# Two transformer blocks in one kernel: the first attention's merge, a weight unit's high half, the output tiles' PSUM banks and a low half stand in another order

## The edit

It does four things at the end of the first attention. For each step of the last two gates, 0.75 steps of `merge(0)` are taken and not 0.5, so its two multiplications and its transposes come one to three steps sooner in the list, among the gate steps, and the transposes stand ahead of the pooled output. In the second unit of gate 3, `take` asks for one unit ahead and not two, so the high half-steps of one more unit (the second of gate 1) come in the list after the two tanh of gate 3 and no longer before them. The counter of the bank ring is moved from 10 to 12, so the output tiles begin at bank 0. The output tiles no longer ask for outstanding low halves after each tile; those are made when a later step asks for their unit.

```diff
     def wide(self, key, j, K=8, bank=None, evac=False):
         uses = [(bank or self.big)((key, j, i)) for i in range(2)]
         for k0 in range(0, K, 4):
-            u = self.take(key)
+            last_gate = key == "gate" and j == 3 and k0 == K - 4
+            u = self.take(key, more=1 if last_gate else 2)
             for i in range(2):
...
-                self.lows()
+                if key != "out":
+                    self.lows()
                 if i == 1:
                     self.done(use.full if last else None)
                     self.ahead(self.n_done + 2)
...
-        fill = self.chain(self.pool_branch(), self.gates(0), self.weaved(self.gates(1), self.merge(0, self.xbank), 0.5))
+        fill = self.chain(self.pool_branch(), self.gates(0), self.weaved(self.gates(1), self.merge(0, self.xbank), 0.75))
         self.weave(self.attention(4, 8), fill, ATTN_RATIO[1])
         self.step("load_grow")
         self.step("warm")
         last = self.merge(1, self.small)
         for _ in range(3):
             next(last)
+        self.rings["big"] += -self.rings["big"] % 4
         out = self.given("out", self.tiles("out", 8))
```

## The program it belongs to

```python
def first_block(x, ...):
    h = rmsnorm(x, norm_attn_g[l])
    u = h @ w_in[l]                                 # 1024 -> 5632
    u_q, u_k, u_v, u_pool, u_gate = jnp.split(u, splits, axis=-1)
    ...
    a = diff_attention(q, k, v, positions, lam, subln_g[l], lam_init)   # 8 heads, 2 x 128 query rows
    p = multiscale_pool(u_pool, w_pool[l], pool_scale[l])
    gates = jax.nn.sigmoid(u_gate.reshape(B, S, N_BRANCHES, D_MODEL))
    merged = gates[:, :, 0] * a + gates[:, :, 1] * p
    x = x + (merged @ w_out[l])
    h2 = rmsnorm(x, norm_mlp_g[l])
    z = jnp.square(jax.nn.relu(h2 @ w_up[l]))
    x = x + (z @ w_down[l])
    return rmsnorm(x, final_norm_g)

def reference(...):
    return second_block(first_block(...), mem_2, ...)
    # sparse attention, gated linear attention, cross attention to a memory, convolutional FFN
```

## Baseline

| what | value |
|---|---|
| median of 3 runs | 837.97 us (837.96 to 838.54) |
| profiled execution: its time, its span | 838.11 us, 836.3 us |
| busy, share of the span | PE 98%, DVE 72%, ACT 54%, POOL 12% |
| chain that ended last | PE 90%, DVE 5%, ACT 3%, DMA 1% |
| granted TensorE clock | 0.996 |
| 140 to 175 us, PE busy by stretches of 5 us | 4.93, 4.24, 5.00, 5.00, 4.03, 5.00, 4.96 us |

### Profiler output for the unedited kernel

The page is one execution under the profiler, slowest core; times in us unless marked ns, Lnnn a source line. Parts: engine busy times, 40 slices in busy tenths (PEclk is TensorE's granted clock), DMA queues, the critical chain, the costliest instruction groups (busy, mean ns, idle before and its releaser), DMA issues.

```text
span 836.3 us, 13102 instructions
## 1 busy us (share of the span) xinstructions
PE 819.2 (98%) x5363; PEld 731.9 (88%) x5363; DVE 598.8 (72%) x946; ACT 455.6 (54%) x801; POOL 96.4 (12%) x106
## 2 busy tenths in 40 slices
PE   6999999999999999999999999999999999999997
PEld 5878887789999888889998799999888999999885
DVE  5878767877666745567579766856768699999744
ACT  6656566545554634454485646652577655544433
POOL 4100000000000000000400000000000455555100
PEclk9999999999999999999999999999999999999999
DMA  9854634455655555465865433335643555565551
GB/s 325 229 169 139 229 117 154 166 161 188 217 193 187 172 194 201 151 206 152 255 187 172 133 111 105 101 101 172 207 152 101 167 186 194 164 198 181 185 188 50
DMA packets 85403, 143.47 MB, mean 172 GB/s; under 512 B 5042, under 2 KB 43216, under 8 KB 85344
## 3 DMA queue, kind: packets, MB, share of 16 engines
q1 hardware_dynamic: 83024, 137.11, 50.4%
q0 software_dynamic: 2160, 5.46, 2.2%
q10 hardware_dynamic: 160, 0.07, 0.0%
HBM read 141.05 MB, written 1.05 MB: 170 GB/s over the span
## 4 chain that ended last, share of the span: by engine, by line
PE 90%; DVE 5%; ACT 3%; DMA 1%; issue 0%; SPq 0%; DVEq 0%; ACTq 0%
PE PS L1266 87%; PE PS L1275 3%; DVE low_r L2338 1%; ACT WK_f L1844 1%; DMA low_f<-in_w_in_dram 1%; ACT high L1847 1%; DVE AR_f L2346 1%; DVE HTl_r L2338 0%; DVE X L2338 0%; ACT HTh L1847 0%; DVE HTl_f L2338 0%; DVE WK_f L2342 0%; DVE X L2346 0%; DVE WK_f L2338 0%; DVE st L2600 0%
## 5 line engine op out<-in xcount | busy, mean ns | idle before, releaser
L2338 DVE TENSOR_TENSOR low_r<-low_f,high 128x1024 fp32r<-128x1024 f32 (+2 forms) x255 | 325.4, 1319 | 82.2 <-ACT high L1847 81.9
L1847 ACT ACTIVATE high<-low_f 128x1024 fp32r<-128x1024 f32 (+1 forms) x263 | 257.2, 1027 | 74.2 <-DMA low_f<-in_w_down_dram 35.1
L1266 PE MATMUL PS<-HTh,high 128*128 128x256 f32 x872 | 249.0, 286 | 0.0
L1266 PE MATMUL PS<-HTl_r,high 128*128 128x256 f32 x872 | 246.6, 283 | 0.0
L1266 PE MATMUL PS<-HTh,low_r 128*128 128x256 f32 x840 | 237.6, 283 | 0.0
L1266 PE MATMUL PS<-high,AR_r 128*128 128x512 f32 (+1 forms) x656 | 193.5, 376 | 1.0 <-DVE AR_f L2346 1.0
L1266 PEld LDWEIGHTS PS<-HTh,high 128*128 128x128 f32 x872 | 166.5, 191 | 1.3 <-issue 1.0
L1266 PEld LDWEIGHTS PS<-HTl_r,high 128*128 128x128 f32 x872 | 166.6, 191 | 0.1
L1266 PEld LDWEIGHTS PS<-HTh,low_r 128*128 128x128 f32 x840 | 160.5, 191 | 0.0
L1266 PEld LDWEIGHTS PS<-high,AR_r 128*128 128x128 f32 (+1 forms) x656 | 116.6, 180 | 25.3 <-DVE AR_f L2346 1.2
L1266 PE MATMUL PS<-low_r,AR_r 128*128 128x512 f32 (+1 forms) x328 | 121.1, 373 | 0.0
(11 more groups left out here) (183 smaller groups left out, 852.0 us busy)
## 6 DMA issues: line engine op xcount, KB each, us to landing
low_f<-in_w_in_dram SPq DMA_DIRECT2D x40, 1024.0 KB, 5.2
low_f<-in_w_up_dram SPq DMA_DIRECT2D x38, 1024.0 KB, 5.2
low_f<-in_w_down_dram SPq DMA_DIRECT2D x27, 1024.0 KB, 4.9
low_f<-in_w_out_dram SPq DMA_DIRECT2D x8, 1024.0 KB, 5.1
low_f<-in_w_xkv_dram SPq DMA_DIRECT2D x4, 1024.0 KB, 5.4
low_f<-in_w_branch_gla_dram SPq DMA_DIRECT2D x2, 1024.0 KB, 5.1
low_f<-in_w_branch_nsa_dram SPq DMA_DIRECT2D x2, 1024.0 KB, 5.0
low_f<-in_w_xq_dram SPq DMA_DIRECT2D x2, 1024.0 KB, 5.3
```

The costliest lines, as they stand in the source:

```text
L1266: return nc.tensor.matmul(o, l, r, start=start, stop=stop, skip_group_check=True)
L1847: return nc.scalar.activation(o, i, ACT.Copy, bias=0.0, scale=1.0)
L2338: return nc.vector.tensor_tensor(o, a, b, op)
```

## Expected

The prediction took TensorE to bound the kernel, standing still for little more than three places. Their waits, 0.83 + 0.97 + 0.28 = 2.08 us, were expected to go and nearly all stay won: 836.0 us, range 835.5 to 837.3 us.

## Measured

New time over old: 0.9965, so close to no change.

The changed kernel takes 835.14 us (median of 5 runs, 834.82 to 836.22) against 837.97 us before (median of 5, 837.54 to 839.66). The ratio is 0.9965 with a 95% interval from 0.9954 to 0.9975: faster, by 2.8 us. The profiled executions have spans of 833.0 and 836.3 us.

The account below looks back on a forecast made before the run.

Parts of the forecast that it names:

- the wait for gate 3's tanh: First of three summed places, before gate 1: TensorE waits for the bank this tanh must read; 0.83 us, expected to go.
- the wait ahead of the first output tile: Second of three summed places: 0.97 us, ending with the pooled output's read of bank 2; expected to go.
- the hidden wait inside a matmul pair: Third of three summed places: a pair takes 0.90 us, its neighbours 0.62; 0.28 us waiting for low parts, expected to go.
- everything after follows TensorE: Later stages, transfers included: slots come free as TensorE reads them, so nearly all the gain stays, giving 836.0 us.
- the second weight unit of gate 1 would come late: Strongest way to a slower kernel: halves reach TensorE late by up to 1.99 + 2.3 us, giving 840.2; slower 0.05.
- the sum 0.83 + 0.97 + 0.28 = 2.08 us: TensorE's waits before gate 1, before the first output tile and in a matmul pair, added as the most to gain.
- the new banks alone: At the first output tile: without the earlier merge, they bring 0.4 us less than the whole 0.97 us.
- the order of the low half: At the slow matmul pair: low parts stand behind four low halves, 4.62 us; two now come later, winning 0.28 us.

## Afterwards

### Why the prediction found the mechanism and sized it too small

**The main cause.** The kernel became faster by 2.83 us (837.97 to 835.14, ratio 0.9965, interval 0.9954 to 0.9975) because three waits of TensorE between 143 and 187 us vanished; the trace shows 2.67 us less in that stretch (43.03 to 40.36) and 465.35 against 465.37 us for the work behind it. The part that carries most is the earlier merge (0.75 of its steps per gate step and not 0.5): with it alone left out, 1.69 of the 2.67 us are lost. Before, the output projection had to wait for a chain behind the last attention product: VectorE's copy of it, ScalarE's squares, ScalarE's rounding of the transposed merged rows, VectorE's subtraction (after 1.18 us of idle time), and then VectorE's read of the pooled output. The earlier merge puts the rounding and the subtraction ahead of the copy; they are done at 157.85 us, and the output starts at 159.00 with no wait. Leaving out the later high half alone loses 1.11 us, the bank turn 0.39, the low half's order 0.11. These add up to more than 2.67, as parts that depend on each other do.

**Right: which waits go, and that the gain stays.** The prediction named the wait for gate 3's tanh, the wait ahead of the first output tile and the hidden wait inside a matmul pair, and all three are gone. It said that everything after follows TensorE, and the work between the up projection and the second FFN is as long as it was to 0.02 us. It feared that the second weight unit of gate 1 would come late. That did not happen: its low halves run from 148.65 us, and TensorE begins the unit at 150.55 with no idle time shown.

**Wrong: the sizes in the sum 0.83 + 0.97 + 0.28 = 2.08 us.** The prediction held this sum for the most that the change can bring, and its range from 835.5 to 837.3 us around 836.0 us missed the measured 835.14. The interval of the runs, 2.1 to 3.9 us, comes close to 2.08; that the sum was too small is clear from the trace. The idle times of the profile were taken as what each wait costs. They count from the modelled end of the matmul before, but with no wait the next matmul starts before that end: the eight attention matmuls are recorded with 1.05 us, and the gate's first matmul starts 0.80 us after the first of them once nothing holds it. So the first wait cost 1.88 - 0.80 = 1.08 us where 0.83 were shown. At the output, four transposes recorded with 0.60 us let the next matmul start 0.35 us after them elsewhere in the changed kernel (137.50 to 137.85); by that, an estimate, the wait was 161.89 - 160.32 - 0.35 = 1.22 us where 0.97 were shown. Between gate 1's first matmul and the first output matmul 1.34 us were won in all, but 0.08 of them are lost again at once: the first output matmul now stands right behind the pooled product, and the next one starts 0.41 us after it and not 0.33. The last 0.04 was not traced to a cause. The third wait was read from durations of neighbouring pairs and not from an idle time, and came out near its 0.28: the rest of the way to the up projection is 0.25 us shorter (25.02 to 24.77), or 0.33 counted from the second output matmul. 1.08 + 1.34 + 0.25 = 2.67.

The Trainium skill, "Perfetto Trace Analysis", section "Identifying the Most-Contended Engine", says that matmul busy time is a poor measure of how close a kernel is to its limit, because pipelined matmuls look smaller in the trace. That they are pipelined the trace confirms, but here the records look longer and not smaller: 1.05 us recorded, 0.80 from start to start.

**Wrong in part: the waits as separate terms.** The prediction added the waits up as if each were won by itself. The sum worked only because all four parts came together. With the later high half alone gate 1 starts 1.07 us sooner, and 0.92 of them come back as a longer wait at the output (0.97 to 1.93 us shown); the kernel stays at a ratio of 1.0004 (0.9995 to 1.0014). The prediction said that the new banks alone would bring 0.4 us less than the whole of the second wait, so still a gain; with the bank turn alone the output does start 0.50 us sooner after gate 1, but the way from there to the up projection is 0.52 longer. In both cases VectorE reaches the work that TensorE needs next hardly sooner, by 0.14 us at the output with the later high half and not at all at the matmul pair with the new banks. And the prediction gave the third wait to the order of the low half. That order left out costs only 0.11 us, because with the earlier merge VectorE starts these subtractions 11.15 us after the output's start and not 11.29; with the merge late and the other three parts kept, the way from the output to the up projection is 24.69 us, so there the order does it. Either of the two takes away most of this wait.

What the earlier merge does at the output is not a matter of a shorter pause on VectorE. In the changed kernel one of its multiplications does stand where VectorE is idle for 1.58 us without it. But with the high half left ahead of the tanh VectorE keeps the pause of 0.84 us that it had before the change, no multiplication fills it, and the way from gate 1's first matmul to the first output matmul is still 14.81 us (16.13 before, 14.79 with all four parts). What the kernels without the second wait share is that the rounding and the subtraction stand ahead of the copy. Whether the filled pause is needed besides when the high half comes later was not tried by itself.

### What to carry to other kernels

Price a wait of TensorE from start to start, against the same pair of instructions where nothing waits, and not by the idle time shown, which was 0.25 us too small at two places here. When several waits in a row end on one helping engine, ask first whether the work that the last of them needs comes sooner on that engine: if not, a wait removed upstream comes back downstream. Such parts must be tried together, since two of them alone won 0.13 and -0.02 us and all four 2.67. The Trainium skill, "Perfetto Trace Analysis", section "Optimization Strategy", advises finding what blocks each gap of the limiting engine and making those dependencies start sooner; the trace agrees: with the merge late the first low part that the output needs is done at 161.14 us, and the output starts at 161.29 after a gap of 1.42 us; with the merge early it is done at 153.87, and the output starts at 159.00 without a gap.

### What the runs showed of the hardware that was not expected

A wait can be there with hardly an idle time to show for it: in the changed kernel with the output's first tile left on its old bank, the next matmul after the pooled product started 1.99 us after the product's start and not 1.55, yet the product is recorded with 1.89 us, so that only 0.10 of the 0.44 us is a gap.
